# Where a fused two-block kernel's attention does its last query and key copies and its compressed sums

### What does this kernel compute?

```python
sc = jnp.einsum('bghqd,bgcd->bghqc', qb, kc).astype(jnp.float32) * scale
p_c = masked_softmax(sc, c_end[None, :] <= t[:, None])
o_c = jnp.einsum('bghqc,bgcd->bghqd', p_c.astype(vc.dtype), vc)
...
out = (gb[..., 0:1] * o_c.astype(jnp.float32) + gb[..., 1:2] * o_s.astype(jnp.float32)
       + gb[..., 2:3] * o_w.astype(jnp.float32))
```

### What does the change do?

On VectorE five pieces leave the end of the query projection and stand between units: `query_los(5)`, `(6)`, `(7)` at the end of units 6, 10 and 14, `key_copies(1)` and `(3)` at the end of units 8 and 12. `key_copies(0)` and `(2)` stay, at n = 4 and 6. The wait for all eight copies moves from unit 0 to unit 16. Since `qr` now has to keep its data into the units, the halves that `keep_half` copies go into `e4`. The maxima of unit 0 move ahead of the compressed subtraction, and the reciprocal and the maxima of unit 1 ahead of the compressed sums; ScalarE takes the first unit's exponentials before the compressed ones; and the compressed transposes with all that follows them stand at the end of unit 2 and not of unit 1. The first two groups of those transposes get a wait for the third low part of unit 0 (`u_lo` 3), whose bank they use. No instruction is added or removed.

```diff
--- before
+++ after
@@ -140,6 +140,7 @@
...
 SLOTS = 4
+DEFERRED = {6: (5, None), 8: (None, 1), 10: (6, None), 12: (None, 3), 14: (7, None)}
 CS_BANKS = (2, 3, 4, 7)
@@ -740,6 +741,8 @@
...
                             pe.wait_ge(cs_lo, t - 1)
+                        else:
+                            pe.wait_ge(u_lo, 3)
                         for g in range(NG):
@@ -750,13 +753,15 @@
...
                     if u == 0 and i == 0:
-                        pe.wait_ge(k_done, 8)
+                        pe.wait_ge(k_done, 4)
                         pe.wait_ge(k_hi_done, 16)
...
                         pe.wait_ge(q_lo_done, s + 1)
+                    if u == UNITS // 2 and i == 0:
+                        pe.wait_ge(k_done, 8)
                     if u >= 1:
@@ -771,8 +776,8 @@
...
                         pe.wait_ge(u_lo, n - 1)
-                    else:
-                        pe.wait_ge(cs_lo, n + 3)
+                    if n == 3:
+                        pe.wait_ge(cs_lo, NT)
                     for kb in USES[x]:
@@ -828,7 +833,7 @@
...
                         turn(u - 2, 2)
-                    if u == 1:
+                    if u == 2:
                         compressed_turned()
@@ -1355,16 +1360,13 @@
...
                         act.wait_ge(o_sum, s - 1)
-                    act.activation(qr[s % 2][0:HD], bank[6 + s % 2][HD:P], ACT.Copy).then_inc(half_kept, 1)
+                    act.activation(e4[0:HD, s % 2], bank[6 + s % 2][HD:P], ACT.Copy).then_inc(half_kept, 1)
 
...
 
-                for half in range(2):
-                    act.wait_ge(cs_vec, CS_SHIFTED + half)
-                    act.activation(e4[:, 2 * half:2 * half + 2], e4[:, 2 * half:2 * half + 2], ACT.Exp).then_inc(cs_exp, 1)
                 for u in range(UNITS + 6):
@@ -1384,7 +1386,11 @@
...
                         exps(u, 3)
-                    if u == 1:
+                    if u == 0:
+                        for half in range(2):
+                            act.wait_ge(cs_vec, CS_SHIFTED + half)
+                            act.activation(e4[:, 2 * half:2 * half + 2], e4[:, 2 * half:2 * half + 2], ACT.Exp).then_inc(cs_exp, 1)
+                    if u == 2:
                         for t in range(NT):
@@ -1907,6 +1913,21 @@
...
 
+            def key_copies(r):
+                for half in range(2):
+                    src, to = slice(half * HD, (half + 1) * HD), slice((1 - half) * HD, (2 - half) * HD)
+                    dve.wait_ge(k_lo_done, 2 * r + half + 1)
+                    kept = kst[src, r // 2, 2 * (r % 2) + half, 1].bitcast(F32)
+                    dve.tensor_copy(kst[to, r // 2, 2 * (r % 2) + half, 1], kept).then_inc(k_done, 1)
+
+            def query_los(c):
+
+                for half in range(2):
+                    rows, to = slice(half * HD, (half + 1) * HD), slice((1 - half) * HD, (2 - half) * HD)
+                    dve.wait_ge(q_hi_done, 2 * c + half + 1)
+                    dve.tensor_tensor(oq[to, 2 * c + half], qr[c % 3][rows], oq[rows, 2 * c + half].bitcast(F32),
+                                      ALU.subtract).then_inc(q_lo_done, 1)
+
             def attention_inputs():
@@ -1956,21 +1977,6 @@
...
 
-                def key_copies(r):
...
-                def query_los(c):
...
@@ -1990,13 +1996,10 @@
...
                         query_los(n - 3)
-                    if n >= 4:
+                    if n in (4, 6):
                         key_copies(n - 4)
                 query_end(6)
-                query_los(5)
                 query_end(7)
-                query_los(6)
-                query_los(7)
 
@@ -2028,9 +2031,12 @@
...
                 both(lambda i: dve.tensor_scalar(s[i], s[i], NEG / 10, None, ALU.max))
+                peaks_first()
                 both(lambda i: dve.tensor_tensor(e[i], e[i], spread(s[i]), ALU.subtract))
                 assert count == CS_SHIFTED + 1
-                peaks_first()
+                inverse(0)
+                for i in range(4):
+                    peak(1, i)
                 dve.wait_ge(cs_exp, 1)
@@ -2043,8 +2049,8 @@
...
 
-                for u in range(UNITS + 4):
-                    now, back = 1 <= u < UNITS, 2 <= u < UNITS + 2
+                for u in range(1, UNITS + 4):
+                    now, back = 2 <= u < UNITS, 2 <= u < UNITS + 2
                     if now:
@@ -2062,7 +2068,10 @@
...
                         keep_lo(u - 2, 2)
-                    if u == 1:
+                    if u in DEFERRED:
+                        c, r = DEFERRED[u]
+                        query_los(c) if r is None else key_copies(r)
+                    if u == 2:
                         for t in range(NT):
@@ -2108,7 +2117,7 @@
...
                 dve.wait_ge(half_kept, s + 1)
-                dve.tensor_tensor(o_f[c % 2][half * HD:(half + 1) * HD], bank[6 + s % 2][0:HD], qr[s % 2][0:HD], ALU.add)\
+                dve.tensor_tensor(o_f[c % 2][half * HD:(half + 1) * HD], bank[6 + s % 2][0:HD], e4[0:HD, s % 2], ALU.add)\
                     .then_inc(o_sum, 1)
```

More of the change, by code:

```diff
@@ L1957, in attention_inputs @@
                 split_w(J0["qproj"] + 1)
-                def key_copies(r):
-                    for half in range(2):
-                        src, to = slice(half * HD, (half + 1) * HD), slice((1 - half) * HD, (2 - half) * HD)
-                        dve.wait_ge(k_lo_done, 2 * r + half + 1)
-                        kept = kst[src, r // 2, 2 * (r % 2) + half, 1].bitcast(F32)
-                        dve.tensor_copy(kst[to, r // 2, 2 * (r % 2) + half, 1], kept).then_inc(k_done, 1)
-                def query_los(c):
-                    for half in range(2):
-                        rows, to = slice(half * HD, (half + 1) * HD), slice((1 - half) * HD, (2 - half) * HD)
-                        dve.wait_ge(q_hi_done, 2 * c + half + 1)
-                        dve.tensor_tensor(oq[to, 2 * c + half], qr[c % 3][rows], oq[rows, 2 * c + half].bitcast(F32),
-                                          ALU.subtract).then_inc(q_lo_done, 1)
                 def query_end(c):
```

### Where does the old version spend its time?

The page is one execution under the profiler, slowest core; times in us unless marked ns, Lnnn a source line. Parts: engine busy times, 40 slices in busy tenths (PEclk is TensorE's granted clock), DMA queues, the critical chain, the costliest instruction groups (busy, mean ns, idle before and its releaser), DMA issues.

```text
span 3143.5 us, 37270 instructions
## 1 busy us (share of the span) xinstructions
PE 3017.3 (96%) x13608; PEld 2468.1 (79%) x13608; DVE 1595.4 (51%) x1838; ACT 1195.0 (38%) x1589; POOL 525.2 (17%) x517
## 2 busy tenths in 40 slices
PE   7999989979999999999999889999999998999997
PEld 6888867868788887788888678888888886788886
DVE  6665356487566634533337844333343336843323
ACT  5553233368555423322222343222322225632221
POOL 1111110235311111211101211111111112511110
PEclk9999999979999999999999989999999999999999
DMA  4222232100122222222232112222322222222222
GB/s 160 96 104 78 98 119 83 54 14 2 60 101 93 81 93 92 102 94 93 85 102 70 54 54 95 103 84 92 108 93 99 85 96 94 81 97 104 89 87 78
DMA packets 47162, 272.63 MB, mean 87 GB/s; under 512 B 5936, under 2 KB 7776, under 8 KB 24800
## 3 DMA queue, kind: packets, MB, share of 16 engines
q1 hardware_dynamic: 47072, 271.42, 24.9%
HBM read 269.29 MB, written 2.11 MB: 86 GB/s over the span
## 4 chain that ended last, share of the span: by engine, by line
PE 83%; DVE 9%; ACT 4%; issue 2%; POOL 1%; DMA 1%; SPq 0%; POOLq 0%; DVEq 0%; ACTq 0%
PE bank L483 26%; PE bank L484 26%; PE bank L485 26%; DVE w_lo L1624 2%; PE bank L779 1%; ACT w_hi L1065 1%; DVE cy L2148 1%; ACT probs L1341 1%; DVE x L1641 1%; PE bank L691 0%; DVE rs L1630 0%; PE bank L795 0%; PE bank L794 0%; DVE rc L2321 0%; POOL r_lo L2591 0%
## 5 line engine op out<-in xcount | busy, mean ns | idle before, releaser
L483 PE MATMUL bank<-h_hi,w_hi 128*128 128x512 f32 x2448 | 964.0, 394 | 24.5 <-DVE w_lo L1624 13.5
L484 PE MATMUL bank<-h_lo,w_hi 128*128 128x512 f32 x2448 | 954.9, 390 | 0.0
L485 PE MATMUL bank<-h_hi,w_lo 128*128 128x512 f32 x2448 | 954.8, 390 | 0.0
L1624 DVE TENSOR_TENSOR w_lo<-w_raw,w_hi 128x2048 fp32r<-128x2048 f32 (+2 forms) x282 | 577.7, 2048 | 576.0 <-ACT w_hi L1065 575.7
L1065 ACT ACTIVATE w_hi<-w_raw 128x2048 fp32r<-128x2048 f32 (+2 forms) x282 | 474.7, 1683 | 335.0 <-PE bank L485 306.8
L483 PEld LDWEIGHTS bank<-h_hi,w_hi 128*128 128x128 f32 x2448 | 460.6, 188 | 133.9 <-issue 14.4
L484 PEld LDWEIGHTS bank<-h_lo,w_hi 128*128 128x128 f32 x2448 | 460.7, 188 | 97.8 <-issue 3.4
L485 PEld LDWEIGHTS bank<-h_hi,w_lo 128*128 128x128 f32 x2448 | 460.5, 188 | 96.9
L483 PE MATMUL bank<-act_hi,w_hi 128*128 128x512 f32 x1056 | 411.7, 390 | 7.3 <-DVE hid L1753 4.7
L485 PE MATMUL bank<-act_hi,w_lo 128*128 128x512 f32 x1056 | 410.9, 389 | 0.0
L484 PE MATMUL bank<-act_lo,w_hi 128*128 128x512 f32 x1056 | 410.8, 389 | 0.0
(11 more groups left out here) (356 smaller groups left out, 3238.5 us busy)
## 6 DMA issues: line engine op xcount, KB each, us to landing
w_raw<-in_w_up SPq DMA_DIRECT2D x132, 1024.0 KB, 4.9
w_raw<-in_w_down SPq DMA_DIRECT2D x96, 704.0 KB, 4.0
w_raw<-in_w_wout SPq DMA_DIRECT2D x12, 1024.0 KB, 4.9
w_raw<-in_w_ple SPq DMA_DIRECT2D x16, 640.0 KB, 3.8
w_raw<-in_w_ein SPq DMA_DIRECT2D x6, 1024.0 KB, 4.9
w_raw<-in_w_kproj SPq DMA_DIRECT2D x4, 1024.0 KB, 4.9
w_raw<-in_w_qproj SPq DMA_DIRECT2D x4, 1024.0 KB, 4.9
w_raw<-in_w_ogate SPq DMA_DIRECT2D x4, 1024.0 KB, 4.8
```

The source lines that it names most:

```text
L483: pe.matmul(out, wh, mh, start=first, stop=False)
L484: pe.matmul(out, wh, ml, start=False, stop=False)
L485: return pe.matmul(out, wl, mh, start=False, stop=final)
L1624: dve.tensor_tensor(w_lo[j % 2][:, 0:n], w_raw[j % 2][:, 0:n], w_hi[j % 2][:, 0:n].bitcast(F32), ALU.subtract).then_inc(w_lo_done, 1)
```

### How fast was the old version?

| | |
|---|---|
| runs (3) | 3147.39, 3144.1, 3144.55 us; median 3144.55 |
| profiled execution, its own time | 3145.3 us |
| its span | 3143.5 us (1.8 us lie around it) |
| TensorE busy | 3017.3 us, 96% of the span |
| VectorE busy | 1595.4 us, 51% |
| ScalarE busy | 1195.0 us, 38% |
| GpSimd busy | 525.2 us, 17% |
| chain that ended last | TensorE 83%, VectorE 9%, ScalarE 4%, issue 2% |

### What was expected?

VectorE was taken to set the pace up to unit 3, then a closed loop through three engines. Entry -3.6, sums +0.9 and pieces +8.0 gave +5.3 us, 3149.8 against the median 3144.55; range 3144 to 3155.

### Did it help?

New time over old: 1.0019, so close to no change.

| | before | changed |
|---|---|---|
| median of 14 runs | 3146.02 us (3143.95 to 3147.6) | 3151.88 us (3148.0 to 3155.64) |
| ratio | | 1.0019, 95% interval 1.0011 to 1.0028 |
| profiled execution | 3145.3 us | 3155.61 us |

The change costs 5.9 us (3.5 to 8.8 by the interval). The verdict on record is "same", since the loss is so small; yet the interval lies clear of no change. The forecast was +5.3.

The account below looks back on a forecast made before the run.

Parts of the forecast that it names:

- Entry: End of the query projection: pieces taken out of VectorE's chain bring the first masked addition forward, -3.6 us.
- a first addition later than 644: Sign of being wrong: the first masked addition, forecast at about 642.6 us, starts after 644 us.
- Sums and transposes: First addition to unit 3's maxima: the new order of compressed sums and transposes makes these maxima +0.9 us later.
- if it stays low through unit 3, up to 1 is lost: Bound on the sums step: TensorE's clock staying low through unit 3 loses up to 1 us.
- The five pieces: Between low part and next unit's maxima: full duration charged, 1.8 per query-low pair, 1.3 per copy pair, +8.0 us.
- The lock falls the other way: Rival at the five places: GpSimd starts its block first, pieces cost 10.8 for 8.0, 3152.7 us; chance 0.25.
- The clock falls: Rival at the five places: TensorE's idle gaps drop its clock, +8 us on the forecast, 3157.8 us; chance 0.07.
- A clock below 1.00 after 671: Sign of being wrong, for the clock rival: TensorE's granted clock is under 1.00 after 671 us.
- The units have slack: Rival in the units: idle time takes up 0.9 us of each piece, pieces cost 3.5, 3145.4 us; chance 0.2.
- The entry wins: Rival: unit slack, early clock and another 1 to 3 us in the entry, -3 to -7, about 3140; chance 0.06.

Follow-up runs that it names:

- e7: The changed kernel with block 5's query lows taken from unit 6 back into the projection, behind the last rotation; ratio to the kernel before 1.0008 (0.9999 to 1.0017).
- e1: The changed kernel with the five moved pieces back in the query projection, new order of sums and transposes kept; ratio to the kernel before 1.0001.
- e5: The kernel before with only the early maxima and ScalarE's exponentials to match, transposes staying at the end of unit 1; ratio to the kernel before 0.9993.
- e6: The kernel before with only the compressed transposes moved to the end of unit 2; ratio to the kernel before 1.0013 (1.0004 to 1.0022).
- e3: The kernel before with the five pieces moved into units, each in front of the unit's reciprocal; ratio to the kernel before 0.9997 (0.9988 to 1.0006).
- e4: The kernel before with the moved work cut into ten single pieces, in front of the reciprocals of ten units; median 3144.63 us, ratio to the kernel before 0.9993.
- e2: The kernel before with only the five pieces moved between units, at the places of the change; ratio to the kernel before 1.002 (1.0011 to 1.0029).

### Why was the prediction right?

It forecast 3149.8 within 3144.0 to 3155.0; the median is 3151.88, the change +5.9 for +5.3. By its steps:

- **Entry**, forecast -3.6: measured -3.51, and -3.39 to -3.41 in the eight other kernels that have this entry. Both new waits are there: 1.54 us in front of the last rotation (GpSimd), 2.06 in front of the additions (TensorE, forecast 2.0). e7 shows that the latter was idle room, since 1.4 us of work fit into it. The sign of being wrong, "a first addition later than 644", was met by the letter (645.18), because the whole stretch ahead ran late in this execution. Counted from block 2's query lows, the addition would stand at 642.75 in the execution before, for a forecast of 642.6.
- **Sums and transposes**, forecast +0.9 at the maxima of unit 3: measured +0.56 there (+28.07 for +27.51), unit 2's maxima at +16.1 (forecast +16.25). But unit 3 then takes 4.43 us for 3.63, as TensorE's clock is still partly down (0.91 in that stretch), and it is +1.35 by unit 6. The step had this as a bound ("if it stays low through unit 3, up to 1 is lost") and left it out of the sum. In e1 and e7, where the clock is up in time, unit 3's maxima stand at +28.41 and +28.43, for a forecast of 28.4, and 1.04 is lost by unit 6. So the chain was sized well; unit 3 adds 0.1, and in the changed kernel's profiled execution the clock another 0.3. The step also lumped two moves with opposite signs: the early maxima gain 0.6 alone, the late transposes lose 3.4 alone (e5, e6).
- **The five pieces**, forecast 8.0: measured 8.49, 3 x 1.96 + 1.30 + 1.31. Pairs of query lows were put at 1.8; their rows take 1.81. That is in part luck: the forecast had VectorE start first and wait once for a whole short block of GpSimd (0.4), but GpSimd started first and VectorE waited twice, 0.13 and 0.27. Beyond the rows the loop grew by 1.86 to the next maxima and by another 0.1 when the exponential of the last block waited too (0.22 us on ScalarE). The mechanism, a loop in which the idle time stands behind the place, is shown by e3 and e4: the same work costs 1.9 and 0.1 us on the other side of the reciprocal.
- **The lock falls the other way**: GpSimd did start first, by 0.09 us, at all five places (691.13 against 691.22 at the first), and yet the price was 1.81, not 2.4. So the rival's condition came true and its price did not: it charged whole blocks, and each low paid only for what was left of a block when it began; see below.
- **The clock falls**: it did not. The granted clock was 1.00 through all five gaps, with TensorE idle 1.49 to 1.51 us at the three of the query lows and 0.97 at the two of the copies. "A clock below 1.00 after 671" is true by the letter, up to 674.05, but there it belongs to the compressed transposes.
- **The units have slack**: refuted by e2.
- **The entry wins**: part of the last scores ran at the high clock (1.86 us at a mean of 0.54, for 1.97 at 0.50 in e7), worth 0.1, and no more. It did not come again in the other kernels with this entry.

### What carries over to other kernels?

Idle time on an engine says where work may go only together with the place: here 0.6 to 1.1 us were free per unit in front of one instruction and nothing in front of the one after it, so the same five pieces cost 8.5 us behind it, 1.95 in front of it, and 0.1 in front of it and cut up. Follow the loop that sets the pace from release to release, put moved work in front of the instruction that waits, cut it to the size of that wait, and see whether the neighbour on a shared resource is idle there. And a move that pulls one part forward and pushes another back should be priced, and tried, as two and together: alone the early maxima gave -0.6 and the late transposes +3.4, together +1.0. Last, compare distances within one stage rather than times from the start, but check the clock there too: rows in the same order differed by 0.3 us through it.

### What did the runs show of the hardware?

A VectorE instruction with two SBUF inputs and a GpSimd instruction that reads SBUF make each other wait, and the wait can be read off the rows. The single instructions at the first place, each from a view of its own moment (a longer one merges them), VectorE's:

```profile
691.22 0.82 DVE L1928 TENSOR_TENSOR oq<-qr,oq 64x512 fp32r<-64x512 f32 x1
692.07 0.96 DVE L1928 TENSOR_TENSOR oq<-qr,oq 64x512 fp32r<-64x512 f32 x1
```

and GpSimd's:

```profile
691.13 0.37 POOL L2528 TENSOR_SCALAR probs<-probs,stat 128x128 f32<-128x128 f32 x1
691.48 1.02 POOL L2528 TENSOR_SCALAR probs<-probs,stat 128x384 f32<-128x384 f32 x1
692.47 1.12 POOL L2528 TENSOR_SCALAR probs<-probs,stat 128x512 f32<-128x512 f32 x1
```

Undisturbed, a query low takes 0.69 us (e4) and GpSimd's blocks of 128, 384 and 512 columns 0.37, 0.59 and 0.70 (kernel before). So each row but the first waited:

| row | took, undisturbed | waited | left of the other engine's row when it began |
|---|---|---|---|
| first query low | 0.82, 0.69 | 0.13 | 0.28, of the 128 columns |
| GpSimd, 384 columns | 1.02, 0.59 | 0.43 | 0.56, of the first low |
| second query low | 0.96, 0.69 | 0.27 | 0.42, of the 384 columns |
| GpSimd, 512 columns | 1.12, 0.70 | 0.42 | 0.56, of the second low |

Each waited for all that was left of the other's row but 0.13 to 0.15 us. The same holds for every one of the 163 query lows and key copies that began inside a GpSimd `tensor_tensor` or `tensor_scalar` in the thirteen traces of this case. The two key copies (0.42 alone) took 0.56 and 0.69 between units. The Trainium skill, "SBUF — State Buffer", "Who interferes with whom", has whoever issues first hold the shared ports for the whole instruction. The traces agree, up to these 0.13 to 0.15 us; whether they lie at the end of the one row or at the start of the other, no run here tells. What is paid is the rest of that instruction, which was short here because the two engines' instructions took turns.

The page's exception for a GpSimd instruction that only writes is confirmed too, as beside GpSimd's memset four lows took 2.84 us, 0.71 each from start to start. The page states it for instructions with two inputs; no key copy ran beside the memset, so for copies, which the prediction names with them, no run shows it.
